# Hybrid attention block on eight cores: the DVE work on a projection block given out in two parts between attention steps, with a look-ahead of six steps

**Profiler page.** One profiled execution on the slowest core, in us unless ns is written; L12 is line 12 of the kernel. 1 busy time (PEld: TensorE's weight loads), 2 busy tenths in 40 slices (PEclk: granted clock), 3 DMA queues, 4 the chain that ended last, 5 costly groups with the idle time before them and its releaser, 6 DMA issues.

```text
span 1303.3 us, 28377 instructions; the slowest of 8 cores (1290.3 to 1303.3 us)
## 1 busy us (share of the span) xinstructions
PE 1187.4 (91%) x8070; PEld 625.4 (48%) x8070; DVE 691.5 (53%) x1817; ACT 526.7 (40%) x950; POOL 233.2 (18%) x559
## 2 busy tenths in 40 slices
PE   2699999968898999889998999999999998999997
PEld 1345545534455555445555644544544433444443
DVE  1425544366877756576676556775643333334334
ACT  3656610136576455666765502535511111111121
POOL 0001000021221322313134102645500100000000
PEclk9889999989999999999999999999999999999999
DMA  7948165643141411503032245223151996443432
GB/s 158 224 142 210 49 99 116 101 84 73 23 91 23 95 30 25 93 18 79 15 79 33 58 89 110 41 47 74 26 102 37 156 163 238 162 162 133 158 130 97
DMA packets 124017, 125.25 MB, mean 96 GB/s; under 512 B 91872, under 2 KB 113376, under 8 KB 114144
## 3 DMA queue, kind: packets, MB, share of 16 engines
q1 hardware_dynamic: 112880, 86.51, 25.0%
q0 software_dynamic: 10992, 36.93, 16.7%
HBM read 124.55 MB, written 16.91 MB: 109 GB/s over the span
## 4 chain that ended last, share of the span: by engine, by line
PE 68%; DMA 14%; DVE 10%; issue 5%; ACT 2%; SPq 1%; DVEq 1%; ACTq 0%; POOL 0%; POOLq 0%
PE bk L948 24%; PE pvt L1095 16%; PE sc L948 12%; PE pvt L1028 6%; PE sc L1003 5%; DMA U<-kr 5%; DMA QYA<-kr 3%; DMA KV<-x 3%; DMA R<-w_big 1%; PE pvt L973 1%; DVE U L1365 1%; DVE QYA L1385 1%; ACT px L1223 1%; DVE px L1487 1%; PE pvt L1073 1%
## 5 line engine op out<-in xcount | busy, mean ns | idle before, releaser
L948 PE MATMUL bk<-R,HT 128*128 128x512 bf16 (+1 forms) x1952 | 510.6, 368 | 12.5 <-DMA R<-w_big 8.6
L1223 ACT ACTIVATE px<-sc 128x512 bf16<-128x512 f32 (+4 forms) x432 | 220.4, 516 | 151.0 <-PE sc L1003 116.7
L948 PEld LDWEIGHTS bk<-R,HT 128*128 128x128 bf16 x1952 | 181.9, 98 | 154.4 <-issue 35.6
L948 PE MATMUL sc<-R,HT 128*128 128x512 bf16 x864 | 195.9, 383 | 2.3 <-DVE tb L1328 2.3
L1003 PE MATMUL sc<-QYA,KV 128*128 128x512 bf16 (+3 forms) x544 | 178.9, 329 | 3.1 <-ACT px L1223 1.8
L1028 PE MATMUL pvt<-KV,px 128*128 128x129 bf16 x1302 | 141.6, 221 | 37.5 <-DVE px L1487 20.3
L1028 PEld LDWEIGHTS pvt<-KV,px 128*128 128x128 bf16 x1302 | 100.9, 98 | 122.5 <-issue 68.6
L948 PEld LDWEIGHTS sc<-R,HT 128*128 128x128 bf16 x864 | 84.3, 99 | 101.9 <-issue 7.5
L1299 DVE TENSOR_TENSOR kr<-ta,tb 128x512 bf16<-128x512 f32 (+2 forms) x128 | 72.4, 576 | 36.4 <-DVE tb L1295 22.9
L1095 PE MATMUL pvt<-HT,QYA 128*128 128x512 bf16 x384 | 90.7, 379 | 0.0
L1290 DVE TENSOR_TENSOR ta<-bk,rt 128x512 f32<-128x512 f32 (+2 forms) x80 | 44.6, 557 | 66.1 <-PE bk L948 59.6
(11 more groups left out here) (162 smaller groups left out, 1435.3 us busy)
## 6 DMA issues: line engine op xcount, KB each, us to landing
R<-w_big POOLq DMA_DIRECT2D x20, 1024.0 KB, 12.8
KV<-x SPq DMA_DIRECT2D x19, 1024.0 KB, 7.6
R<-x SPq DMA_DIRECT2D x8, 1024.0 KB, 5.7
out<-KV SPq DMA_DIRECT2D x8, 1024.0 KB, 3.9
out<-R SPq DMA_DIRECT2D x7, 1024.0 KB, 3.9
rt<-ropeA SPq DMA_DIRECT2D x64, 96.0 KB, 2.9
HT<-w_out POOLq DMA_DIRECT2D x6, 1024.0 KB, 16.6
QYA<-x SPq DMA_DIRECT2D x5, 1024.0 KB, 7.1
```

What stands on the lines that cost most here:

```text
L948: i = e.matmul(p.BK[b.bank][:, 0:b.w], lhsT=p.HT[:, kc, b.tt * 128:(b.tt + 1) * 128], rhs=w_[:, kc, :], start=(kc == 0), stop=(kc == 15))
L1223: e.activation(out=p.PX[s.f % NPX][0:rows, s.lo:s.hi], in_=p.BK[s.f % 2][0:rows, s.lo:s.hi], func=ACTF.Exp, scale=1.0 / math.sqrt(128.0)). ...
```

**Starting point.**

- median of 3 runs: 1303.6 us (1301.61 to 1303.76)
- profiled execution, its own time: 1304.34 us
- its span, slowest core (core 1): 1303.3 us
- spans of the eight cores: 1290.3 to 1303.3 us
- granted TensorE clock of the cores: 0.982 to 0.987
- busy over the span: PE, DVE, ACT: 1187.4 (91%), 691.5 (53%), 526.7 us (40%)
- 300 to 400 us: PE, DVE, ACT busy: 85.28, 73.08, 63.89 us
- 400 to 500 us: 93.94, 65.46, 55.46 us
- 500 to 600 us: 88.69, 66.47, 62.51 us
- 600 to 700 us: 89.54, 67.26, 66.69 us
- 700 to 800 us: 99.03, 59.51, 27.93 us
- score matmuls of attention A, line 1003: 544 of 329 ns

**Task.**

```python
h = _rmsnorm(x, norm_g[l]); proj = h @ w_in[l]
qa = _rope(...); kc = _compress(_rope(kca), ...); vc = _compress(vca, ...)
o_cmp, p_cmp = _compressed_attention(qa, kc, vc)
sel_idx = _select_blocks(p_cmp, S)             # top 16 of 32 blocks of 64 keys, per token
o_sel = _selected_attention(qa, _rope(ksa), vsa, sel_idx)
o_win = _banded_attention(qa, _rope(kwa), vwa, 512)
y_a = (g0 * o_cmp + g1 * o_sel + g2 * o_win) * silu(za)
y_b = _banded_attention(_rope(qb), _rope(kb), vb, 128, sinks) * silu(zb)
x = x + concatenate([y_a, y_b]) @ w_out[l]
return _rmsnorm(x, final_g)
```

**Modification.** The DVE work on a block becomes two items, `post` (the products, or the first operation of a gated block) and `sum` (the last operation). In attention A they are not put right behind the block's last matmul but kept in a list, one of them given out per step, behind the scores and the mask of that step, and none in a step in which a unit ends or a search runs. Both are forced out before their bank is used again. The ACT tanh of a gated block moves with `post`. Outside attention A both items follow each other as before. The look-ahead `LA` is 6 for 5; the bank is given to the selection's transpose from step +8 of the look-ahead (before +6) up to the same step as before, and the mask loads stand two steps behind it, for three.

```diff
-LA = 5
+LA = 6
@@ dense
         self.add("mm", b, 0, 16)
+        self.add("post", b)
+        self.add("sum", b)
@@ merge
+    ends = []
+    def end(b=None):
+        while ends and (b is None or b in [x for _, x in ends]):
+            o.add(*ends.pop(0))
+            if b is None:
+                return
     def left_out(u):
-        spread, spread_at = u, i + 3
+        spread, spread_at = u, i + 2
         free = bank if cur is None else 9 - bank
+        end(o.bank_of[free])
@@ piece
                 bid, tt = seg["todo"].pop(0)
+                end(o.bank_of.get(bank))
                 cur = [o.block(bid, tt, bank), 0]
...
                 cur, bank = None, 9 - bank
+                ends.extend([("post", b), ("sum", b)])
+                if head == "attn_b":
+                    end(b)
                 o.add("kt", b)
@@ the loop over steps
+        busy = la <= i and steps[i - la].last
...
         if search is not None and i == found:
             o.add("topk", search)
-            search = None
+            search, busy = None, True
...
             o.add("mul", steps[i - MUL_AT])
+        if ends and not busy:
+            end()
@@
     if _u.sel is not None:
         TOPK_AT[_u.steps[0].f + LA + 1] = _u
-        NBT_AT[_u.steps[0].f + LA + 6] = _u
-        NBT_BY.add(_u.steps[0].f + LA + 12)
+        NBT_AT[_u.steps[0].f + LA + 8] = _u
+        NBT_BY.add(_u.steps[0].f + LA + 11)
@@ act_program
-        elif kind == "mm" and it[3] == 16:
+        elif kind == "post":
             post(it[1])
@@ dve_program: rope cut in two; the gated block in the same way
+    def rope_sum(b, nh, d, outs):
+        w = nh * d
+        ta = p.TA[:, 0:w].rearrange("p (h d) -> p h d", h=nh)
+        tb = p.TB[:, 0:w].rearrange("p (h d) -> p h d", h=nh)
         e.wait_ge(p.dve_pm, b.rd)
         wait_kr_free(e, p, b)
         for o in outs:
             e.tensor_tensor(out=o, in0=ta, in1=tb, op=ALU.add).then_inc(p.dve_kr, 1)
@@
-        elif kind == "mm" and it[3] == 16:
+        elif kind == "post":
             post(it[1])
+        elif kind == "sum":
+            post_sum(it[1])
```

More of the change, by code:

```diff
@@ L379, in flush @@
             piece(16)
+        while ends:
+            end()
     for i in range(len(steps) + la):
@@ L1272, in dve_program @@
     e.wait_ge(p.d_c1, 32)
-    n_kr = 0
     nf = 0
@@ L1276, in dve_program, with rope @@
     nu = 0
-    def rope(b, c0, nh, d, outs, copies=()):
-        nonlocal n_kr
+    def rope(b, nh, d, copies=()):
         hd = d // 2
@@ L1284, in rope @@
         w = nh * d
-        ps = p.BK[b.bank][:, c0:c0 + w]
+        ps = p.BK[b.bank][:, 0:w]
         ps3 = ps.rearrange("p (h d) -> p h d", h=nh)
-        ta = p.TA[:, 0:w].rearrange("p (h d) -> p h d", h=nh)
         tb = p.TB[:, 0:w].rearrange("p (h d) -> p h d", h=nh)
-        e.wait_ge(p.dve_kr, n_kr)
+        e.wait_ge(p.pe_pm, b.n + 1)
+        e.wait_ge(p.d_rt[b.r % NRT], 16 * (b.r // NRT + 1))
+        e.wait_ge(p.dve_kr, b.kd0)
         e.tensor_tensor(out=p.TA[:, 0:w].rearrange("p (h d) -> p h d", d=hd),
@@ L1299, in rope @@
             e.tensor_tensor(out=o, in0=ta, in1=tb, op=ALU.add).then_inc(p.dve_kr, 1)
-            n_kr += 1
     def post(b):
-        nonlocal n_kr
         if b.bid in ROPED:
-            kr = p.KR[b.j % NKR]
-            e.wait_ge(p.pe_pm, b.n + 1)
-            e.wait_ge(p.d_rt[b.r % NRT], 16 * (b.r // NRT + 1))
             pm = p.BK[b.bank]
@@ L1312, in post, with post_sum @@
                     e.memset(p.VW[1][:, :, 128:129], 1.0)
-                rope(b, 0, 2, 128, [kr[:, 0:256].rearrange("p (h d) -> p h d", h=2)],
-                     [(p.VS[1][:, b.tt, 0:128], pm[:, 256:384]), (p.VW[1][:, b.tt, 0:128], pm[:, 384:512])])
+                rope(b, 2, 128, [(p.VS[1][:, b.tt, 0:128], pm[:, 256:384]), (p.VW[1][:, b.tt, 0:128], pm[:, 384:512])])
             elif b.bid == KB_VB:
-                kd = kr[:, 0:256].rearrange("p (k c d) -> p k c d", k=2, c=2)
-                rope(b, 0, 2, 64, [kd[:, :, 0, :], kd[:, :, 1, :]],
-                     [(p.VB[:, b.tt, :, 0:64], pm[:, 128:256].rearrange("p (k d) -> p k d", k=2))])
+                rope(b, 2, 64, [(p.VB[:, b.tt, :, 0:64], pm[:, 128:256].rearrange("p (k d) -> p k d", k=2))])
             elif b.bid in (QB0, QB1):
-                rope(b, 0, 8, 64, [kr[:, 0:512].rearrange("p (h d) -> p h d", h=8)])
+                rope(b, 8, 64)
             else:
-                rope(b, 0, 4, 128, [kr[:, 0:512].rearrange("p (h d) -> p h d", h=4)])
+                rope(b, 4, 128)
+        elif b.bid in GATED:
+            e.wait_ge(p.act_pm, b.ra)
+            e.scalar_tensor_tensor(out=p.TB, in0=p.TA, scalar=1.0, in1=p.BK[b.bank][:, 0:512], op0=ALU.add,
+                                   op1=ALU.mult).then_inc(p.dve_pm, 1)
+    def post_sum(b):
+        kr = p.KR[b.j % NKR] if CHUNKS[b.bid] else None
+        if b.bid == K1_V1:
+            rope_sum(b, 2, 128, [kr[:, 0:256].rearrange("p (h d) -> p h d", h=2)])
+        elif b.bid == KB_VB:
+            kd = kr[:, 0:256].rearrange("p (k c d) -> p k c d", k=2, c=2)
+            rope_sum(b, 2, 64, [kd[:, :, 0, :], kd[:, :, 1, :]])
+        elif b.bid in (QB0, QB1):
+            rope_sum(b, 8, 64, [kr[:, 0:512].rearrange("p (h d) -> p h d", h=8)])
+        elif b.bid in ROPED:
+            rope_sum(b, 4, 128, [kr[:, 0:512].rearrange("p (h d) -> p h d", h=4)])
         elif b.bid in GATED:
@@ L1326, in post @@
             o = {ZA0: p.QYA[:, 0:4, ts_], ZA1: p.QYA[:, 4:8, ts_], ZB0: p.QB[0][:, :, ts_], ZB1: p.QB[1][:, :, ts_]}[b.bid]
-            e.wait_ge(p.act_pm, b.ra)
-            e.scalar_tensor_tensor(out=p.TB, in0=p.TA, scalar=1.0, in1=p.BK[b.bank][:, 0:512], op0=ALU.add,
-                                   op1=ALU.mult).then_inc(p.dve_pm, 1)
             e.wait_ge(p.dve_pm, b.rd)
@@ L1333, in post @@
             wait_kr_free(e, p, b)
-            e.scalar_tensor_tensor(out=p.KR[b.j % NKR].rearrange("p (c d) -> p c d", c=4),
+            e.scalar_tensor_tensor(out=kr.rearrange("p (c d) -> p c d", c=4),
                                    in0=p.TB.rearrange("p (c d) -> p c d", c=4), scalar=0.5, in1=o, op0=ALU.mult,
                                    op1=ALU.mult).then_inc(p.dve_kr, 1)
-            n_kr += 1
     def finish_a(u):
```

**Predicted.** PE was taken to bound attention A, stopping for DVE's late masks and unit ends. 1303.6 less 17 us of mask waits and 2 us at compressed unit ends gave 1285 us, 8 in 10 between 1273 and 1298.

**Effect.** New time over old: 0.9868, so faster.

The changed kernel takes 1286.95 us in the median, against 1303.68 us before: a ratio of 0.9868, 95% interval 0.9847 to 0.9888. A second measurement, beside the later experiments, gave 0.9859 (0.9843 to 0.9876), 1282.5 us. Runs in which the cores of one die showed a lower granted clock than the others and took some per cent longer are left out of every comparison, which leaves two of the kernel with the work put off in one piece, and so no interval for it.

The account below looks back on a forecast made before the run.

Parts of the forecast that it names:

- PE is bound by DVE's lateness: Attention A, about 300 to 720 us: PE bounds but stops for DVE, about 31 us for masks and compressed unit ends.
- Two thirds of 25.3 us of mask waits: Attention A: PE's waits for masks, 20.7 and 4.6 us, of which about 17 us were expected to go.
- Two of 5.5 us at the end of units: PE's waits at a compressed unit's end in attention A: 2 us go, since finished units are no longer behind a block.
- a block's whole work, over 2.2 us: DVE in attention A: products of 0.69 and twice 0.41 us and a sum of about 0.7 us stand before masks.
- DVE stands in front of a block that PE has not finished: Attention A: DVE reaches a block before its matmuls or tanh finish, 17.3 and 10.5 us, with masks behind it.
- the 28 us of standing: DVE's waits for a block's matmuls and tanh in attention A, 17.3 and 10.5 us; most should go.
- Later `kr` transposes have slack: Attention A: later `kr` transposes and bank releases have slack, since a block lasts several steps; no size given.
- the strongest way to slower: Selection's transpose up to three steps later, masks land later: PE stands 10 us, 1313 us if nothing gained; slower 0.07.

**Why the prediction was right in time, and partly wrong in what earned it.**

The main cause of the measured gain: PE, which bounds attention A, stood 43.2 us there (mean of the eight cores) and now stands 26.6, 16.6 us less. The waits for masks alone fell by 16.9 us, from 25.1 to 8.2; all other kinds together stayed as they were. Both parts of the change earn it. The kernel before with a look-ahead of six and nothing else gives 0.9886 of the time, the new placement of the DVE work with the old look-ahead 0.9923, and the whole change 0.9868 and 0.9859. With the placement undone and the look-ahead kept the kernel took 1290.3 us, with it 1282.5 us on the same chip. So the look-ahead gives 0.0114 alone and 0.0055 to 0.0064 on top of the placement, the placement 0.0077 alone and 0.0055 on top of the look-ahead.

1. *PE is bound by DVE's lateness between 300 and 720 us, and an earlier mask is an earlier end.* Right. PE's waits in the stretch fell by 16.6 us, the mean span of the cores by 19.1 us, and the later stages kept it: PE's waits behind 720 us are 9.6 us before and 10.8 after. (A step lasts 0.87 us, 544 scores in the 475 us from the first to the last, and not 0.8: they begin before 280 us.)

2. *Two thirds of 25.3 us of mask waits go, 17 us.* Right in size, 25.3 to 8.3 us on the profiled cores. The two thirds were an estimate without a working, so that they came out this near is partly luck.

3. *Two of 5.5 us at the end of units go.* The sum of all waits at unit ends did not change, 9.5 and 9.3 us. The one row that the prediction looked at fell from 5.5 to 1.7 us, but the rows of the other unit ends (the selection's scores and the final additions) rose from 2.6 + 1.7 to 3.0 + 4.6 us. The look-ahead alone pushes the waits at unit ends up to 13.5 us, and the placement brings them back down to 9.3.

4. *Masks come late since DVE takes its work in order and a block's whole work, over 2.2 us, stands in front of them; worse, DVE stands in front of a block that PE has not finished, 17.3 us, or whose tanh is not there, 10.5 us, with the masks behind it.* The first half is right, the second failed. In the kernel before, 18.8 of the 25.1 us of mask waits have work on a block in the 3 us before the mask, but 0.6 us have DVE standing for a block's matmuls there and 2.3 us have it standing for a tanh. The prediction left out that 16.8 us of the same waits have work on the end of a unit in these 3 us. The experiments fit: with the look-ahead alone DVE stood 21.3 us for blocks (19.5 before, means of the cores), and the mask waits fell to 10.4; with the work put off but given out in one piece it stood only 4.9 us, yet the mask waits were 12.5 us and the time 1297 us. What costs PE is how long DVE does something else when a mask is due: 2.20 us for a block of full width in one piece, 1.27 us for the longer part of one cut in two. The Trainium skill, page "PSUM — Partial Sum Buffer", section "Engine vs sequencer instructions", says that the queues of VectorE, ScalarE and GpSimd are strictly first in, first out. The trace agrees: in the kernel with the block in one piece the next mask starts at 334.89 us, as the block's last operation ends, with no idle time between them.

5. *Most of the 28 us of standing goes.* Less than half of it: for the matmuls 17.3 to 4.1 us, for the tanh 10.5 to 11.6 us. The tanh moved in ACT's order together with the DVE operation that waits for it. Leaving the tanh at its old place wasn't tried.

6. *Later `kr` transposes have slack; the strongest way to slower is a later mask chain, with 10 us that PE would stand.* The time did not get longer, but the slack was not there in one place. DVE waited 10.2 us for mask loads, 4.0 before (means of the cores), and PE waited with it once on each core: 3.6 us before, 3.6 us in the changed kernel, 0.4 us with the look-ahead alone. So the loads hold nearly half of the mask waits that are left, 3.6 of 8.2 us, and take back what the longer look-ahead had gained there. In the trace the write of the kept blocks, ready at 290.61 us, stands in SyncE's queue until 297.96 us behind the transpose of a block whose sum DVE ends at 295.92. The later bank and the later loads are not the main reason: with them kept and the block's work done at once PE's wait is 0.4 us, and with them undone it is 2.4 us, the ratio 0.9875. That a write issued ahead of the transpose would take these waits away was not tried.

So the total, 1303.6 - 17 - 2 = 1285 us against 1287, is one term that was sized well and one that wasn't there. The standing, to which the prediction gave part of the first, hardly entered it: a shorter piece of DVE's work in front of each mask and one step more of slack earned it.

**What to carry to other kernels.**

When an in-order engine serves a stream that the bounding engine waits for and also has larger jobs, first lengthen the look-ahead by a step, which costs one number here and earned 0.0114 of the time; then cut the jobs at the place where they would stand for their own result, and give them out in steps that are otherwise light. Putting a job off whole was worth nothing here: with the look-ahead of six in it, the kernel took 0.997 of the time of the kernel before, and with the work at once 0.9914. An engine's idle time in front of its own work is no measure of what its client loses. Take the client's waits one by one and look at what the engine did just before each. And look at who else waits for a job that is put off: here a queue of transfers stood behind it.

**What was unexpected.**

- Two measures against one row of waits don't add: alone 0.0114 and 0.0077, together 0.0132 to 0.0141.
- The order of a queue of transfers ties PE to work that looks unrelated: a block's sum on DVE, a transpose, the kept blocks, the masks.
- With the block's work put off in one piece the granted clock is lower, 0.981 in the mean of the cores against 0.986 in the changed kernel on the same chip, and 0.981 again in its second run. (The changed kernel's first measurement had 0.984.) An estimate of what this costs is the busy time of PE, about 1187 us, times 0.0045, 5.4 us, which with the 8.0 us of waits makes 13.4 of the 13.9 us. Why the clock is lower stays open. Two cores of each:

```profile
core 0: 1296.0 us, clock 0.980
core 1: 1287.9 us, clock 0.977
```

```profile
core 0: 1272.3 us, clock 0.984
core 1: 1282.8 us, clock 0.984
```

The first pair is the kernel with the work in one piece, the second the changed kernel beside it.
